# First weights in four pieces with an input tile each, first squares summed on VectorE, angles behind the first inverse root, four products on zeros ahead

## The edit

Chunk 0's first half is loaded, split and used in four pieces of 128x256, each followed by one tile of x in the queue; its second half comes behind the fourth tile. VectorE adds the first squares, where GpSimd did, and ScalarE computes them in another order, all ahead of the third weight unit. The small operations on the lower bounds move behind the splits. The angles go from steps s0 and s2 of VectorE's projections to s2 and s3, their sines and cosines on ScalarE from s2 and s3 to s4 and s5. TensorE first runs four float32 products of 128x512 on a tile of zeros, whose result nobody reads.

```diff
@@ -472,16 +472,31 @@
         def sp_first(e):
-            for h in range(2):
-                cs = slice(h * UNIT, (h + 1) * UNIT)
-                e.dma(slot(0)[:, cs], chunks[0][0][:, cs]).then_inc(*(sent("raw0", 0) if h else sent("first")))
-                for i in range(4 * h, 4 * h + 4):
-                    e.dma(Xt[:, i, :], I["x"][i]).then_inc(*sent(f"in{i}"))
+            for k in range(4):
+                cs = slice(k * 256, (k + 1) * 256)
+                e.dma(slot(0)[:, cs], chunks[0][0][:, cs]).then_inc(*sent(f"first{k}"))
+                e.dma(Xt[:, k, :], I["x"][k]).then_inc(*sent(f"in{k}"))
+            e.dma(slot(0)[:, UNIT:SLOT], chunks[0][0][:, UNIT:SLOT]).then_inc(*sent("raw0", 0))
+            for i in range(4, 8):
+                e.dma(Xt[:, i, :], I["x"][i]).then_inc(*sent(f"in{i}"))
+        def act_first(e, k):
+            cs = slice(k * 256, (k + 1) * 256)
+            e.wait_ge(*at(f"first{k}"))
+            e.act(unit(0)[0][:, cs], slot(0)[:, cs], ACT.Copy).then_inc(*(did("w_hi", 0) if k == 3 else did("k_hi", k)))
+        def dve_first_lo(e, k):
+            cs = slice(k * 256, (k + 1) * 256)
+            hi, lo = unit(0)
+            e.wait_ge(*(at("w_hi", 0) if k == 3 else at("k_hi", k)))
+            e.tt(lo[:, cs], slot(0)[:, cs], hi[:, cs].bitcast(F32), SUB).then_inc(
+                *(did("w_lo", 0) if k == 3 else did("k_lo", k)))
         def act_hi(e, u):
             if u < len(units):
                 n, h = units[u]
-                e.wait_ge(*(at(f"raw{n % NRAW}", n) if u else at("first")))
+                e.wait_ge(*at(f"raw{n % NRAW}", n))
                 if u >= NUNIT:
                     e.wait_ge(*used(u - NUNIT))
                 e.act(unit(u)[0], slot(n)[:, h * UNIT:(h + 1) * UNIT], ACT.Copy).then_inc(*did("w_hi", u))
@@ -542,7 +557,8 @@
                 u0 = chunks[n][2]
                 for h in range(2):
                     u = u0 + h
-                    e.wait_ge(*at("w_lo", u))
+                    if u:
+                        e.wait_ge(*at("w_lo", u))
                     wh, wl = unit(u)
                     final = ci == len(l.chunks) - 1 and h == 1
                     for m in range(2):
@@ -551,6 +567,8 @@
                         for k in range(4):
                             kt = ci * 8 + h * 4 + k
                             xh, xl, made = operand(l, kt)
+                            if u == 0:
+                                e.wait_ge(*(at("w_lo", 0) if k == 3 else at("k_lo", k)))
                             e.wait_ge(*at(*made))
                             cs = slice(k * 256 + m * 128, k * 256 + (m + 1) * 128)
                             first = ci + h + k == 0
@@ -799,7 +817,7 @@
         def pe_sum(e, n, sq):
-            e.wait_ge(*at("nrm_pool", n, "add", 5))
+            e.wait_ge(*at("nrm_dve" if n < 0 else "nrm_pool", n, "add", 5))
             e.mm(bk(7), c("ones"), RS, True, False)
             e.wait_ge(*at("nrm_act", n, "sq", 6))
             e.mm(bk(7), c("ones"), sq[:, 0:S], False, False)
@@ -1465,23 +1483,18 @@
         def first_square(e, i):
             if i in (3, 4, 5, 6, 7):
-                e.wait_ge(*at("nrm_pool", -1, "add", i - 2))
+                e.wait_ge(*at("nrm_dve", -1, "add", i - 2))
             o = RS if i == 0 else mixes[0].scratch[:, i % 2 * S:(i % 2 + 1) * S]
             e.act(o, Xt[:, i, :], ACT.Square).then_inc(*did("nrm_act", -1, "sq", i))
         def win_act(e, x):
-            def squares():
-                for i in range(4, 8):
-                    first_square(e, i)
             def evac(e, hp):
                 e.wait_ge(*at("att_pe", x.ly, "o", 4 * hp + 3))
                 e.act(HHt[:, 4 + hp, :], bk(7), ACT.Copy).then_inc(*did("att_act", x.ly, "hi", hp))
             steps = {f"s{0 if x.ly else 1}": lambda: act_root(e, 2 * x.ly - 1)}
             if x.ly == 0:
-                steps["s0"] = squares
-                steps["s2"] = steps["s3"] = lambda: next(sines)
+                steps["s4"] = steps["s5"] = lambda: next(sines)
                 sines = act_tables(e, 64, x.tab, 64)
             yield from between(act_lins(e, x.head + x.tail, True), **steps)
             att = att_act(e, x.ly, x, full, evac)
@@ -1503,7 +1516,7 @@
             steps = {"s1": lambda: dve_inverse(e, 2 * x.ly - 1), "s4": lambda: dve_column(e, 2 * x.ly - 1)}
             if x.ly == 0:
-                steps["s0"], steps["s2"] = first_angles, lambda: next(angles)
+                steps["s2"], steps["s3"] = first_angles, lambda: next(angles)
                 angles = dve_tables(e, 64, x.tab, c("invf64"))
             steps[f"s{ROT - 1}"] = lambda: rot_angles(e, x)
             for i in range(9):
@@ -3070,20 +3083,27 @@
         def act_program(e):
             e.dma(V[:, :], I["vecs"]).then_inc(*sent("vec"))
+            def high(i):
+                e.wait_ge(*at(f"in{i}"))
+                e.act(HHt[:, i, :], Xt[:, i, :], ACT.Copy, v("an0", i)).then_inc(*did("nrm_act", -1, "hi", i))
+            for k in range(4):
+                act_first(e, k)
+                if k == 0:
+                    e.wait_ge(*at("vec"))
+                high(k)
             e.wait_ge(*at("set_dve", "le"))
             e.act(le0, le0, ACT.Exp)
             e.act(le1, le1, ACT.Exp).then_inc(*did("set_act", "le"))
-            def high(i):
-                e.wait_ge(*at(f"in{i}"))
-                e.act(HHt[:, i, :], Xt[:, i, :], ACT.Copy, v("an0", i)).then_inc(*did("nrm_act", -1, "hi", i))
-            act_hi(e, 0)
-            for i in range(4):
-                high(i)
+            first_square(e, 0)
             act_hi(e, 1)
             e.wait_ge(*at("set_pool", "eps"))
-            for i in range(4):
-                high(4 + i)
+            for i in (4, 5):
+                high(i)
+                first_square(e, i - 3)
+            high(6)
+            high(7)
+            for i in range(3, 8):
                 first_square(e, i)
             for x in mixes:
                 ly, f = x.ly, x.ffn
@@ -3107,12 +3127,34 @@
             mo_act(e)
         def dve_program(e):
+            e.fill(mixes[0].Sc[:, 0:S], 0.0).then_inc(*did("set_dve", "zeros"))
+            dve_first_lo(e, 0)
             e.wait_ge(*at("vec"))
             e.tt(both, v("fn1", 0, 8), v("mixg", 0, 8), MUL)
             e.tt(lm, lbv[:, 0, :], lbv[:, 1, :], MAX).then_inc(*did("set_dve", "lm"))
             e.wait_ge(*last("set_dve"))
             e.tt(le0, lbv[:, 0, :], lm, SUB)
             e.tt(le1, lbv[:, 1, :], lm, SUB).then_inc(*did("set_dve", "le"))
+            def add(i):
+                e.wait_ge(*at("nrm_act", -1, "sq", i))
+                if i > 1:
+                    e.wait_ge(*at("nrm_dve", -1, "add", i - 1))
+                e.tt(RS, RS, mixes[0].scratch[:, i % 2 * S:(i % 2 + 1) * S], ADD).then_inc(*did("nrm_dve", -1, "add", i))
+            dve_next(e, -1, 0)
+            for k in range(1, 4):
+                dve_first_lo(e, k)
+                dve_next(e, -1, k)
+            dve_lo(e, 1)
+            dve_next(e, -1, 4)
+            dve_next(e, -1, 5)
+            add(1)
+            dve_next(e, -1, 6)
+            add(2)
+            dve_next(e, -1, 7)
+            for i in range(3, 6):
+                add(i)
             e.wait_ge(*at("set_act", "le"))
             e.tt(ls, le0, le1, ADD).then_inc(*did("set_dve", "ls"))
             e.wait_ge(*last("set_dve"))
@@ -3129,10 +3171,6 @@
             for i in range(2):
                 e.ts(oml[i], lbs[i], -1.0, 1.0, MUL, ADD).then_inc(*did("set_dve", "oml", i))
             e.wait_ge(*last("set_dve"))
-            for i in range(8):
-                if i % 4 == 0:
-                    dve_lo(e, i // 4)
-                dve_next(e, -1, i)
             for x in mixes:
                 ly, f = x.ly, x.ffn
                 weave(MIX_DVE, u=win_dve(e, x), c=rec_dve(e, x))
@@ -3157,11 +3195,6 @@
             e.fill(eps, 1e-6)
             e.fill(eps2, 1e-12)
             e.fill(gneps, 64e-5).then_inc(*did("set_pool", "eps"))
-            for i in range(1, 6):
-                e.wait_ge(*at("nrm_act", -1, "sq", i))
-                if i > 1:
-                    e.wait_ge(*at("nrm_pool", -1, "add", i - 1))
-                e.tt(RS, RS, mixes[0].scratch[:, i % 2 * S:(i % 2 + 1) * S], ADD).then_inc(*did("nrm_pool", -1, "add", i))
             for x in mixes:
                 weave(MIX, u=win_pool(e, x), c=rec_pool(e, x))
                 for l in x.out:
@@ -3174,6 +3207,10 @@
             mo_pool(e)
         def pe_program(e):
+            z = mixes[0].Sc[:, 0:S]
+            e.wait_ge(*at("set_dve", "zeros"))
+            for _ in range(4):
+                e.mm(bk(7), z[:, 0:128], z)
             for x in mixes:
                 ly, f = x.ly, x.ffn
                 outs = pe_lins(e, x.out)
```

## What the kernel has to compute

```python
def rms_norm(x, w):
    xf = x.astype(jnp.float32)
    y = xf * lax.rsqrt(jnp.mean(xf * xf, axis=-1, keepdims=True) + RMS_EPS)
    return (y * w.astype(jnp.float32)).astype(x.dtype)

# first_block
for layer in range(DEPTH):
    h = rms_norm(x, attn_norm_w[layer])
    proj = h @ w_in[layer]                       # 1024 x 3072
    a_q, a_i, a_zf, a_zb, a_g, b_u, c_q, c_k, c_v = jnp.split(proj, SPLIT_POINTS, axis=-1)
    o_a = hgrn2_mixer(a_q, a_i, a_zf, a_zb, a_g, lb_all[layer])
    o_b = fourier_mixer(b_u)
    o_c = dilated_attention_mixer(c_q, c_k, c_v, positions)   # rotary: cos, sin of positions * inv_freq
    ...
```

## The kernel as it stood

| what | before |
|---|---|
| time, median of 3 runs | 2196.2 us (2192.58 to 2197.61) |
| the profiled execution's own time | 2193.25 us |
| its span | 2191.4 us |
| TensorE matmul busy | 2140.6 us, 98% |
| VectorE busy | 1323.2 us, 60% |
| ScalarE busy | 950.8 us, 43% |
| GpSimd busy | 189.1 us, 9% |
| chain that ended last | PE 90%, DVE 5%, ACT 2%, issue 1%, DMA 1% |
| VectorE busy from 30 to 70 us | 37.06 of 40 us |

### Profiler output for the unedited kernel

How to read it: one execution, slowest core, us unless ns; L and a number is a source line. 1 busy time by engine, 2 the same in 40 slices (tenths; PEclk the granted TensorE clock), 3 DMA queues, 4 the chain that set the end, 5 groups by cost and what they waited for, 6 DMA issues and landing times.

```text
span 2191.4 us, 32956 instructions
## 1 busy us (share of the span) xinstructions
PE 2140.6 (98%) x13984; PEld 1677.7 (77%) x13984; DVE 1323.2 (60%) x1976; ACT 950.8 (43%) x1442; POOL 189.1 (9%) x159
## 2 busy tenths in 40 slices
PE   8999999999999999999999999999999998999997
PEld 6886788888888786888888875666888467777775
DVE  8887555245437877464255454767433454888887
ACT  5446533222334357422123332343222134888885
POOL 1230000000001310100000200000000010222220
PEclk9999999999999999999999999999999997999999
DMA  5222133322221230222222222111111343799985
GB/s 189 68 83 78 44 121 120 120 96 96 96 96 63 72 101 32 77 98 99 98 99 98 100 82 83 65 61 64 70 58 40 125 195 119 297 349 366 354 342 217
DMA packets 54999, 275.68 MB, mean 126 GB/s; under 512 B 13142, under 2 KB 13398, under 8 KB 26048
## 3 DMA queue, kind: packets, MB, share of 16 engines
q1 hardware_dynamic: 45344, 264.32, 33.3%
q0 software_dynamic: 8928, 8.33, 1.1%
q10 hardware_dynamic: 576, 0.87, 0.1%
HBM read 268.31 MB, written 29.36 MB: 136 GB/s over the span
## 4 chain that ended last, share of the span: by engine, by line
PE 90%; DVE 5%; ACT 2%; issue 1%; DMA 1%; POOL 0%; DVEq 0%; POOLq 0%; ACTq 0%
PE psum L123 87%; PE psum L126 3%; DVE A_mix L136 1%; ACT A_mix L130 1%; DVE WL L136 1%; DMA A_moe<-h_rows,A_moe 1%; DVE A_second L136 1%; DVE A_mix L156 0%; DVE A_second L144 0%; ACT WH L130 0%; ACT A_mix L133 0%; DVE A_mix L162 0%; DMA V<-in_vecs 0%; ACT R_moe L130 0%; ACT HH L130 0%
## 5 line engine op out<-in xcount | busy, mean ns | idle before, releaser
L136 DVE TENSOR_TENSOR WL<-raw,WH 128x1024 fp32r<-128x1024 f32 x236 | 300.6, 1276 | 351.2 <-ACT WH L130 350.7
L130 ACT ACTIVATE WH<-raw 128x1024 fp32r<-128x1024 f32 x236 | 247.3, 1054 | 348.8 <-PE psum L123 333.3
L123 PE MATMUL psum<-HH,WH 128*128 128x512 f32 x736 | 302.2, 411 | 17.5 <-DVE HL L144 10.1
L123 PE MATMUL psum<-R_op,WH 128*128 128x512 f32 x1024 | 316.2, 390 | 0.0
L123 PE MATMUL psum<-R_ffn,WH 128*128 128x512 f32 x1024 | 315.4, 389 | 0.0
L123 PE MATMUL psum<-HH,WL 128*128 128x512 f32 x736 | 290.2, 394 | 0.0
L123 PE MATMUL psum<-HL,WH 128*128 128x512 f32 x736 | 290.0, 394 | 0.0
L123 PEld LDWEIGHTS psum<-R_op,WH 128*128 128x128 f32 x1024 | 192.2, 188 | 40.9 <-issue 1.0
L123 PEld LDWEIGHTS psum<-R_ffn,WH 128*128 128x128 f32 x1024 | 192.2, 188 | 40.0
L123 PE MATMUL psum<-R_moe 128*128 128x512 f32 x800 | 199.0, 405 | 6.0 <-DVE ring_moe L136 3.6
L123 PE MATMUL psum<-R_ffn,WL 128*128 128x512 f32 x512 | 199.2, 389 | 0.0
(11 more groups left out here) (206 smaller groups left out, 2993.8 us busy)
## 6 DMA issues: line engine op xcount, KB each, us to landing
ring_moe<-in_w_gu SPq DMA_DIRECT2D x64, 1024.0 KB, 10.7
raw<-in_w_in SPq DMA_DIRECT2D x41, 1024.0 KB, 4.9
raw<-in_w_up SPq DMA_DIRECT2D x32, 1024.0 KB, 4.9
raw<-in_w_down SPq DMA_DIRECT2D x32, 1024.0 KB, 4.9
ring_moe<-in_w_dn SPq DMA_DIRECT2D x32, 1024.0 KB, 7.3
raw<-in_w_out SPq DMA_DIRECT2D x12, 1024.0 KB, 4.9
kept<-A_second SPq DMA_DIRECT2D x20, 256.0 KB, 2.2
A_mix<-A_mix SPq DMA_DIRECT2D x64, 64.0 KB, 2.0
```

Of the source, the lines that this page charges most:

```text
L123: return self.raw.matmul(o, l, r, start=start, stop=stop)
L130: return self.raw.activation(o, i, f, scale=scale)
L136: return self.raw.tensor_tensor(o, a, b, op)
```

## Measured

New time over old: 1.0020, so close to no change.

The changed kernel takes 2199.84 us (median of 19 runs, 2194.17 to 2207.53), the kernel before 2196.3 us (19 runs, 2190.62 to 2201.37): a ratio of 1.0020, 95% interval 1.0011 to 1.0029, so it is slower. The profiled execution took 2199.86 us, its span 2198.1 us.

What follows compares the result with a forecast made beforehand. TensorE, busy for 98% of the span, was taken to set the end. Of a 3 us lead at the start, 1 to 3 us would be kept, likeliest 2 us, giving 2194.2 us, range 2189.5 to 2197.5.

Steps and rivals of the forecast that it cites:

- First real product near 7.1 us: Start of the kernel: splitting tile by tile, about 1 us per pair, lets real products start then instead of at 10.06 us.
- Products of the first projection done near 20 us and the sums' products near 22.3 us: TensorE's first projection: its products and then its sums finish at these times; before, the sums ended at 25.3 us.
- The lead of 3 us: TensorE at the end of the first projection's sums: 3 us ahead of the kernel before, not all of it kept.
- VectorE's inverse root of the mean square near 23.2 us: VectorE after the sums: the inverse root begins then instead of at 28.13 us, with 4.8 us of angles still to do.
- VectorE would lose the slow splits beside GpSimd's adds: VectorE at the start: four slow splits (5.84 us) go, five adds of about 0.65 us come.
- The step that failed: VectorE from the inverse root on: no more than some tenths ahead in work; 1 to 3 us of TensorE's lead kept.
- the lead would turn into a longer wait: TensorE at 72 us: its lead partly becomes a longer wait; 1 to 3 us is kept, likeliest 2 us.
- TensorE's wait for weights, which it puts at 5.5 us: TensorE near 72 us: it waits 5.5 us for weights split behind VectorE's wait of 0.82 us.
- The prediction's way to the other side: Delayed angles and the third unit's split hold up ScalarE and VectorE; 72 us wait grows 6 us beyond the lead, 2201 us.
- The third unit's split: Weight split now behind all squares: with the delayed angles, said to hold ScalarE and VectorE up in the slower case.

## Review

### Why the prediction was wrong

It forecast 2194.2 us, 2 us faster; the kernel is slower, by a ratio of 1.0020 (1.0011 to 1.0029), some 4.4 us (the medians differ by 3.5).

The start was forecast well, in part by luck. First real product near 7.1 us, set by the splits: 7.59, but set by the products on zeros; without them it starts at 6.26. Products of the first projection done near 20 us and the sums' products near 22.3 us: the sums began at 20.43 and the next real product at 22.60 us. The lead of 3 us was 2.7. VectorE's inverse root of the mean square near 23.2 us: 23.93. That VectorE would lose the slow splits beside GpSimd's adds held too (1.41 us for two, against 5.84 for four). The Trainium skill, SBUF — State Buffer, "SBUF: two separate sides", has a VectorE operation with two inputs in on-chip memory contend with GpSimd's reads; the trace agrees: before, four splits ahead of GpSimd's adds took 2.73 us and four beside them 5.84.

The step that failed: with the inverse root early and 4.8 us of angles behind it, the prediction took VectorE to be level with before or some tenths ahead, and kept 1 to 3 us of TensorE's lead at TensorE's next wait for weights, near 72 us. It counted VectorE's work and did not step ScalarE's program, where the moved sines and their table load now stand ahead of the logarithm that VectorE's scan (the recurrent mixer's) waits for. The scan came 3.02 us later, not tenths earlier. The distance from the inverse root to the scan shows it:

| kernel | inverse root us | scan us | between us | median us |
|---|---|---|---|---|
| before | 28.13 | 49.36 | 21.23 | 2196.3; 2194.82 beside the last four kernels |
| the change | 23.93 | 52.38 | 28.45 | 2199.84 |
| change, angles and sines in old steps | 28.24 | 49.48 | 21.24 | 2195.25 |
| before, angles and sines moved | 26.86 | 55.31 | 28.45 | 2201.06 |
| change, sines behind the logarithm | 24.48 | 50.46 | 25.98 | 2197.71 |
| change without the zeros | 24.54 | 52.99 | 28.45 | 2198.2 |

Moving angles and sines adds 7.22 us between the inverse root and the scan, with the rest of the change or without it, and the root came only 4.20 us earlier: 7.22 - 4.20 = 3.02 us, which is how much later the scan stands. Of the 7.22 us, 2.47 are the sines and the table load between the sigmoids and the logarithm (put behind the logarithm, they leave 25.98). The other 4.75 fit the first half of the angles, now behind the root (32.43 to 37.31 us). Before, it ran while the sums were still on their way: with angles and sines moved and nothing else changed, the root began at 26.86 us, against 28.13, so the first half held the root up by only 1.27 us, and the scan came 7.22 - 1.27 = 5.95 us later. The work was mostly free in its old place and fully on the path in its new one.

The main cause of the measured outcome is this move: with it alone the kernel before takes 2201.06 us (ratio 1.0030, 1.0020 to 1.0040), and with it undone the changed kernel takes 2195.25 us (ratio 1.0005, 0.9997 to 1.0014).

TensorE's lead was worth next to nothing. With the old steps restored it was 2.4 us ahead at the end of the first projection, waited for weights 1.49 us until 36.87 us and 1.76 us until 77.17 us, and of the lead 0.36 us was left there (77.17 against 77.53); the time was that of before. The prediction had the limit in hand: it cites VectorE's wait of 0.82 us for TensorE at 72.05 us, and with VectorE's own work no shorter, a lead of TensorE can take away no more than this wait (with the old steps VectorE starts there at 71.29 us, 0.76 sooner). It saw that the lead would turn into a longer wait, but still kept 2 us.

Two of its numbers don't come out of the rows. TensorE's wait for weights, which it puts at 5.5 us, is 1.35 us, until 77.53 us; 5.5 us, from 72.07 to 77.53, is how long the chain of waits is off TensorE. And 6 us beyond the lead, added to 2196.2, is 2202.2 us and not its 2201.

The prediction's way to the other side named delayed angles, with 6 us more wait and a chance of 0.07. The angles were right, and the size is 5.2 us from lead to lag (2.7 ahead at the sums, 2.5 behind at 80.07 us). The low chance follows from the step that failed: stepping ScalarE would have shown the sines ahead of the logarithm. The third unit's split, which it named beside them, held nothing up: VectorE waited 0.41 us for it, and undoing the move of angles and sines alone restored the time.

ScalarE's table load takes 1.28 us on each row of these stretches, and the sine behind it starts 0.01 us after its end (load 45.73 to 47.01 us, sine at 47.02 us). The Trainium skill, ScalarE: Activation LUTs, "What ACT_TABLE_LOAD costs", gives about 1283 ns for the load, which agrees, and a drain of about 1380 ns with it, which no row here shows.

Left open: in the profile of the change a further 1.2 us is lost near 170 us, where TensorE waits for VectorE behind copies of rotary halves through the DMA queue. With the lag of 2.5 us that makes 3.7 us, near the difference of the medians, 3.5. Single profiles show 0.97 us there with angles and sines moved alone, 0.39 with the change and the old steps, 0.72 with the sines late, 0.21 without the zeros and none before; why, and whether it belongs to the change, stays open.

### What to carry to other kernels

Work that stands in front of a result is not on the path while that result's own inputs are still on their way; before moving it behind, see when the inputs of what it is to make room for arrive, and count only the difference. Step the programs of all engines in order through the stretch, ScalarE's short operations and table loads too: what is moved out of one engine's idle time can land between a producer and its reader. A faster start on the busiest engine gains only if the next wait of that engine isn't set by the others.

### Not expected

The distance from inverse root to scan repeated to 0.01 us: 28.45 us in three kernels, 21.23 and 21.24 in two, although TensorE's clock, its waits and the landings at the start differed between these runs.

A wait of 1.8 us on TensorE near 47 us was followed by the lower clock level in one profile (0.85 and 0.81 granted from 45 to 55 us) and by the full clock in another kernel with the same wait. In the first it put TensorE back by about 1.7 us (from 0.72 us ahead of the kernel before to 1.02 us behind it) and cost nothing at 80.07 us, because TensorE waited for VectorE next. In two other kernels (the change with the sines behind the logarithm, and without the zeros) the lower level came behind the wait near 80 us, where TensorE sets the pace, and 176 products took 30.10 us there, against 28.52.

The products on zeros did bring the full pace from the second real product on; without them the first real product starts at 6.26 us, 1.33 us sooner, at the slow pace, and the inverse root begins at 24.54 us against 23.93, or 24.48 in another kernel that has them. Their length differs too: 6.70 us in the change, 5.46 us with the old steps, where the first real product starts at 6.36 us. So no gain from them is shown.
